# Rotary partners of queries and keys: transfers between partitions in place of a matrix product

## The chip, the cores and the metric

The kernel runs on one core of one Trainium2 chip. The metric is the device time in microseconds (us) of one launch. Lower is better. The five engines are called by their names here: TensorE (PE in the profile), VectorE (DVE), ScalarE (ACT), GpSimd (POOL) and SyncE (SP), which only issues transfers. A queue that issues transfers is written SPq, ACTq or POOLq in the profile.

## The reference

One step of a streaming encoder with two layers, for 256 new frames of one stream (prompt) and 32 frames of another (sample, with 512 cached frames). Each layer is a half-step feed-forward, a mixer and a second half-step feed-forward. The mixer projects its input once into all of its parts: gated convolution inputs a and g, queries q, keys k, values v, and the queries, key and head weights of an indexer. The indexer picks, for every query, the keys that it may attend to (top 64 of the prompt, top 136 of the sample). Queries and keys of both kinds are rotated first:

```python
def apply_rope(x, cos, sin):
    half = x.shape[-1] // 2
    ...
    x1 = x[..., :half].astype(jnp.float32)
    x2 = x[..., half:].astype(jnp.float32)
    return jnp.concatenate([x1 * c - x2 * s, x2 * c + x1 * s], axis=-1).astype(x.dtype)
```

A head has 64 dimensions, so each dimension needs its partner 32 dimensions away.

## The kernel before, in words

Everything is held transposed: features on the 128 partitions, the T = 288 frames of both groups along the free dimension. A projection column block of 128 features is a **unit**: 24 matmuls of 128x128 by 128x288, three for each of eight feature chunks, since a float32 weight is split into a high and a low part. SP loads 256 columns at a time into one of two slots of `raw`; ScalarE makes the high part `whi` (`split_hi`, L426 to L432), the low part `wlo` is made by GpSimd in the mixer (`split_lo`, L1119 to L1123) and by VectorE elsewhere; TensorE multiplies (`triple`, L1192 to L1196). Four slots of `whi` and `wlo` make ScalarE and GpSimd run up to four units ahead.

The mixer's 24 units come in the order indexer queries (0 to 3), a (4 to 7), g (8 to 11), q (12 to 15), k (16 to 19), v (20 to 23). Their weights are loaded in steps of four units. Every engine runs its own list of instructions in order, written out by hand, and waits on semaphores.

The stretch that matters here lies between the g units and the first attention logits:

- **SP** (`block.sync`): when the convolution inputs are there it issues `replicate(0)`, sixteen copies from `ext` to `rep` (L341 to L346), then `in_step(m, 5, ...)`, the two loads of the v weights (L320), then `replicate(1)`, sixteen more, then the loads of `w_out`.
- **ScalarE** (`mixer`, from L542): `split_next(k)` splits unit k + 4. Its loop at L603 splits units 17 to 23. Then come `save_sample_keys` (small copies of the sample's new keys, each behind a rotation total, L606), `save_proj` (values out of PSUM, L545) and the split of the first `w_out` unit.
- **VectorE** (L1011 to L1030): 17 rounds of top-k (`top_round`, L938). In rounds 9 to 16 it does `qk_products(r - 9)`, in rounds 11 to 16 `qk_total(r - 11)`, so the total of a head pair is due two rounds after its products. Behind the rounds stand four masks for the sample (L1026), then the last two totals.
- **TensorE** (L1439 to L1458): the q, k and v units, with `qk_partner` after most of them; then, once all totals are done, the logits of four heads (`logits(0)`, L1497), the last v unit and the other four heads.

A rotation of a head pair (128 partitions, two heads), k = 0 to 7 for four pairs of q and four of k, is in the kernel before: VectorE writes `ropa` = source x cosR and `ropb` = source x sinR (L901, L902), both from PSUM to SBUF, TensorE multiplies `ropb` by a signed permutation matrix `swap` into the source's PSUM bank (L1342), and VectorE adds `ropa` (L906):

```python
dve.tensor_tensor(ropa[rows, k % 3, :], src, cos[rows, :], ALU.mult).then_inc(rope_prod, 1)
dve.tensor_tensor(ropb[rows, k % 3, :], src, sin[rows, :], ALU.mult).then_inc(rope_prod, 1)
...
pe.matmul(bank(b), swap[:], ropb[:, k % 3, :], start=True, stop=True).then_inc(rope_mm, 1)
...
dve.tensor_tensor(tile, ropa[:, k % 3, :], bank(b), ALU.add).then_inc(rope_done, 1)
```

`ropa` and `ropb` have three slots. `rope_done` counts 13 totals per layer: the indexer's key, its four query pairs, then the eight pairs of q and k. The indexer's rotations use the same helpers and stay as they are.

Of the kernel before, what the change touches and what calls it, by code (L numbers as in the profile page):

```python
# [15 lines left out]
ALU = mybir.AluOpType  # L16
# [6 lines left out]
T = SEQ + DEC  # L23
# [63 lines left out]
def build(nc, ins, consts, outs):  # L87
    (y_prompt, y_sample, prompt_k, prompt_v, prompt_ki, prompt_conv,
     sample_k, sample_v, sample_ki, sample_conv) = outs
    with ExitStack() as ctx:  # L90
# [113 lines left out]


        const_in = sem("const_in")
        ident_in = sem("ident_in")
        taps_in = sem("taps_in")
        taps_T = sem("taps_T")
# [38 lines left out]
        state_in = sem("state_in")  # L248
        cos_ready = sem("cos_ready")
        rope_mm = sem("rope_mm")  # L250
        rope_prod = sem("rope_prod")
        rope_done = sem("rope_done")
        wi_T = sem("wi_T")
# [164 lines left out]
        def _(act):  # L418
# [123 lines left out]
            def mixer(m, s):  # L542
# [57 lines left out]
                gate(2)  # L600
                split_next(Q)
                gate(3)
                for k in range(Q + 1, V):  # L603
                    split_next(k)

                def save_sample_keys(hp):  # L606
                    act.wait_ge(rope_done, 13 * m + 9 + hp + 1)
# [1 line left out]
                                   ACT.Copy).then_inc(kTs_ready, 1)  # L609

                save_sample_keys(0)
                save_sample_keys(1)
                save_proj(V, 4)
                split_next(V)
                save_sample_keys(2)
                save_sample_keys(3)
                def save_conv(ct):
# [142 lines left out]
        def _(dve):  # L760
# [76 lines left out]
            def ffn(f, s, g, hq_next, g_next):  # L837
                u = ffn_unit(f)

                def up_step(i, first):  # L840
                    if first:
                        split_quad(u + 4, i, 0)
                        split_quad(u + 4, i, 1)
                        rms_x(s)
                    b0 = (4, 5, 7, 3) if first else (0, 1, 2, 3)
                    for j in range(2):
                        dve.wait_ge(w_used, u + 4 * i + j + 1)
                        dve.tensor_tensor(sil[:, j * T:(j + 1) * T], bank(b0[j]), rinv[:], ALU.mult).then_inc(gr_ready, 1)  # L848
# [24 lines left out]
                ud = u + U_UP  # L873
                clear_acc(s)

                def down_step(i, last):
                    for d in range(2):
                        for j in range(6):
                            c = 4 * i + 2 * d + j - 4
                            if j >= 4 and c < KD - 1:  # L880
                                add_sq(s, c, j - 4)
                            jj = 6 * d + j + 4
                            r, half = divmod(jj % 12, 2)
                            if jj < 12 or i == 0 or not (last or jj == 15):
                                split_lo(ud + 12 * i + jj, r % 2, jj % 4, half, PARTS[r % 3] if jj < 12 else 8)

                down_step(0, False)
                if f % 2 == 0:
                    dve.wait_ge(tail_hi, f // 2 + 1)
                    dve.tensor_tensor(wtlo[:], wtail[:], wthi[:].bitcast(F32), ALU.subtract).then_inc(tail_lo, 1)  # L890
                down_step(1, f == 2 * DEPTH - 1)
                residual(s, g, hq_next, g_next)

            def mixer(m, s, g, hq_next, g_next):
# [7 lines left out]
                    dve.tensor_tensor(ropb[rows, k % 3, :], src, sin[rows, :], ALU.mult).then_inc(rope_prod, 1)  # L902

                def rope_total(k, tile, b):
                    dve.wait_ge(rope_mm, 13 * m + k + 1)
                    dve.tensor_tensor(tile, ropa[:, k % 3, :], bank(b), ALU.add).then_inc(rope_done, 1)  # L906

                def index_products(k):
# [4 lines left out]
                    rope_total(1 + k, proj[:, (QI + k) * T:(QI + k + 1) * T], (6, 7, 5, 6)[k])  # L913

                def qk_products(k):
                    dve.wait_ge(w_used, u + Q + k + 1)
                    rope_products(5 + k, bank(PROJ_BANK[(Q + k) // 4] + k % 4), cosR, sinR)

                def qk_total(k):
                    rope_total(5 + k, proj[:, (Q + k) * T:(Q + k + 1) * T], PROJ_BANK[(Q + k) // 4] + k % 4)  # L920

                def glu_gate(k):
                    dve.wait_ge(w_used, u + G + k + 1)
# [29 lines left out]
                            mine[o] = n_chain[0]  # L953

                if m == 0:
                    dve.wait_ge(const_in, 16 * 4)
# [4 lines left out]
                index_products(0)  # L961
                index_products(1)
                rms_x(s)
                dve.wait_ge(rope_mm, 13 * m + 1)
# [153 lines left out]
        def _(pool):  # L1118
# [43 lines left out]
            for m in range(DEPTH):  # L1162
# [12 lines left out]
                if m:  # L1175
                    pool.wait_ge(rope_done, 13 * m)
                pool.tensor_tensor(cosR[:], cosT[:], rinv[:], ALU.mult).then_inc(cos_ready, 1)
                pool.tensor_tensor(sinR[:], sinT[:], rinv[:], ALU.mult).then_inc(cos_ready, 1)
                with pool.Fori(1, 6) as i:
                    step(u + 4, i)  # L1180
# [10 lines left out]
        def _(pe):  # L1191
# [135 lines left out]
            def mixer(m, s, hq):  # L1327
# [111 lines left out]
                def qk_partner(k):  # L1439
                    partner(5 + k, PROJ_BANK[(Q + k) // 4] + k % 4)  # L1440
# [5 lines left out]
                qk_partner(0)  # L1446
                in_unit(Q + 3, 7)
                qk_partner(1)
                for k in range(4):
                    pe.wait_ge(u_ready, 4 * m + k + 1)  # L1450
                    in_unit(K + k, k)
                    qk_partner(2 + k)
                pe.wait_ge(rope_done, 13 * m + 6)
                in_unit(V, 4)
                qk_partner(6)
                pe.wait_ge(rope_done, 13 * m + 7)
                in_unit(V + 1, 5)
                qk_partner(7)  # L1458
                def conv(ct):

                    pe.wait_ge(rep_in[ct // 2], 256 * (m + 1))
# [227 lines left out]
```

## Time and profile before

| | |
|---|---|
| median of 3 runs (lowest to highest) | 1290.49 us (1287.89 to 1292.38) |
| the profiled execution, its own time | 1291.38 us |
| its span, first to last instruction | 1289.5 us |
| TensorE busy | 1241.2 us (96%) |
| VectorE, ScalarE, GpSimd busy | 788.0 us (61%), 605.8 us (47%), 195.8 us (15%) |
| mean granted TensorE clock | 0.987 of full speed |
| chain that ended last, by engine | PE 79%, DVE 13%, ACT 3%, issue 2%, SPq 2%, DMA 1% |

A busy share is the time in which an engine had an instruction running, over the whole span. A timeline lists instructions in order of time, with the time from the start of the span and the duration; a number behind x says how many are merged into one row, and brackets give the engine's idle time before it and what ended it. In these rows one float32 matmul of L1342 counts as two. The chain that ended last follows the work back from the last instruction, at each step to what released it. The time of a transfer counts from its issue to its landing.

### The profile page before, as it was taken

Reading aid. Unit: us, or ns where it says so; the run is one execution under the profiler, and the core shown is the slowest. Engines: PE = TensorE matmul, PEld = TensorE weight load, DVE = VectorE, ACT = ScalarE, POOL = GpSimd, SP = SyncE. Lnnn points to the kernel's source line nnn. Section 1 sums busy time; section 2 is a strip of 40 time slices with the busy share of each in tenths; the row PEclk is TensorE's granted clock in tenths of the full one; section 3 lists DMA queues with packets and bytes.
Section 4 is the critical chain, followed back from the end, with each engine's and each line's share of the span. In section 5 each row is a group of like instructions: output and inputs, shape, how many; then the busy total and the mean of one; then the engine's idle time right before and its main releaser. Section 6 shows DMA issues by size and latency. Waiting matters only on the chain.

```text
span 1289.5 us, 24677 instructions
## 1 busy us (share of the span) xinstructions
PE 1241.2 (96%) x9557; PEld 1178.9 (91%) x9557; DVE 788.0 (61%) x1424; ACT 605.8 (47%) x1002; POOL 195.8 (15%) x134
## 2 busy tenths in 40 slices
PE   5999999999988999999989999999999799999997
PEld 4999999989857899999989999998996599999997
DVE  3676654679534776664486665448992557766543
ACT  3544444453447654444355444445424755444442
POOL 5000000265600200000040000006554001000000
PEclk9999999999988999999999999999999899999998
DMA  6454644535711355545435545454382043545451
GB/s 187 132 179 157 192 158 151 192 99 144 215 45 62 122 166 165 161 163 172 156 99 169 189 163 174 163 172 164 99 223 95 22 131 128 188 163 163 147 175 42
DMA packets 186101, 189.83 MB, mean 147 GB/s; under 512 B 9348, under 2 KB 181644, under 8 KB 186030
## 3 DMA queue, kind: packets, MB, share of 16 engines
q1 hardware_dynamic: 185230, 188.20, 46.0%
q8 instruction: 51, 0.84, 0.3%
q0 software_dynamic: 416, 0.51, 0.2%
q10 hardware_dynamic: 384, 0.13, 0.0%
q14 instruction: 20, 0.16, 0.0%
HBM read 179.21 MB, written 3.93 MB: 142 GB/s over the span
## 4 chain that ended last, share of the span: by engine, by line
PE 79%; DVE 13%; ACT 3%; issue 2%; SPq 2%; DMA 1%; DVEq 0%; ACTq 0%
PE ps L1194 24%; PE ps L1196 23%; PE ps L1195 23%; PE ps L1471 3%; DVE x L817 2%; DVE hl L782 2%; DVE score L950 2%; SPq L345 2%; DVE m L948 2%; DVE upd L809 2%; DVE wlo L772 1%; ACT whi L431 1%; PE ps L1342 1%; DMA raw<-in_w_out 1%; PE ps L1618 1%
## 5 line engine op out<-in xcount | busy, mean ns | idle before, releaser
L1194 PE MATMUL ps<-hh,wlo 128*128 128x288 f32 x1920 | 579.4, 302 | 15.1 <-DVE hl L782 6.3
L1195 PE MATMUL ps<-hl,whi 128*128 128x288 f32 x1920 | 569.3, 297 | 0.0
L1196 PE MATMUL ps<-hh,whi 128*128 128x288 f32 x1920 | 567.5, 296 | 0.0
L772 DVE TENSOR_TENSOR wlo<-raw,whi 128x1024 fp32r<-128x1024 f32 (+1 forms) x285 | 342.2, 1202 | 315.3 <-ACT whi L431 311.9
L431 ACT ACTIVATE whi<-raw 128x1024 fp32r<-128x1024 f32 (+1 forms) x336 | 347.3, 1036 | 299.1 <-PE ps L1196 252.0
L1194 PEld LDWEIGHTS ps<-hh,wlo 128*128 128x128 f32 x1920 | 362.9, 189 | 23.0 <-issue 11.5
L1195 PEld LDWEIGHTS ps<-hl,whi 128*128 128x128 f32 x1920 | 363.4, 189 | 1.3
L1196 PEld LDWEIGHTS ps<-hh,whi 128*128 128x128 f32 x1920 | 364.3, 190 | 0.0
L1122 POOL TENSOR_TENSOR wlo<-raw,whi 128x1024 fp32r<-128x1024 f32 x51 | 122.0, 2405 | 684.2 <-ACT whi L431 684.1
L1194 PE MATMUL ps<-ghi,wlo 128*128 128x288 f32 x704 | 208.4, 296 | 0.0
L1195 PE MATMUL ps<-glo,whi 128*128 128x288 f32 x704 | 207.7, 295 | 0.0
L1196 PE MATMUL ps<-ghi,whi 128*128 128x288 f32 x704 | 207.0, 294 | 0.0
L1196 PEld LDWEIGHTS ps<-ghi,whi 128*128 128x128 f32 x704 | 132.6, 188 | 0.0
L1195 PEld LDWEIGHTS ps<-glo,whi 128*128 128x128 f32 x704 | 132.1, 188 | 0.0
L1194 PEld LDWEIGHTS ps<-ghi,wlo 128*128 128x128 f32 x704 | 131.9, 187 | 0.0
L481 ACT ACTIVATE sil<-sil 128x288 f32<-128x288 f32 x88 | 38.8, 445 | 153.0 <-DVE sil L848 153.0
L488 ACT ACTIVATE ghi<-gt 128x288 f32 (+1 forms) x88 | 39.1, 445 | 33.4 <-DVE gt L865 27.2
L861 DVE TENSOR_TENSOR gt<-ps,rinv 128x288 f32<-128x288 f32 x88 | 40.0, 454 | 20.1 <-PE ps L1196 20.1
L848 DVE TENSOR_TENSOR sil<-ps,rinv 128x288 f32<-128x288 f32 x88 | 39.7, 454 | 15.4 <-PE ps L1196 13.9
L1136 POOL TENSOR_TENSOR accx<-accx,sq 128x288 f32<-128x288 f32 x48 | 41.7, 870 | 27.1 <-ACT sq L448 25.2
L865 DVE TENSOR_TENSOR gt<-gt,sil 128x288 f32<-128x288 f32 x88 | 40.3, 458 | 3.0
L464 ACT ACTIVATE ysq<-ps 128x288 f32<-128x288 f32 x48 | 19.8, 412 | 46.6 <-PE ps L1196 46.6
(195 smaller groups left out, 927.2 us busy)
## 6 DMA issues: line engine op xcount, KB each, us to landing
raw<-in_ffn_w_up SPq DMA_DIRECT2D x88, 1024.0 KB, 5.1
raw<-in_ffn_w_down SPq DMA_DIRECT2D x32, 1024.0 KB, 5.0
raw<-in_w_in SPq DMA_DIRECT2D x24, 1024.0 KB, 5.2
raw<-in_ffn_w_down SPq DMA_DIRECT2D x16, 768.0 KB, 4.2
raw<-in_w_out SPq DMA_DIRECT2D x8, 1024.0 KB, 6.1
rep<-ext SPq DMA_DIRECT2D x64, 86.5 KB, 3.5
kc<-in_cache_k SPq DMA_DIRECT2D x2, 1024.0 KB, 8.4
vc<-in_cache_v SPq DMA_DIRECT2D x2, 1024.0 KB, 10.4
```

Of the source, the lines that this page charges most:

```text
L431: act.activation(whi[:, split_slot, 0:n, :], raw[:, raw_slot, 0:n, half * P:(half + 1) * P], ACT.Copy).then_inc(hi_ready, 1)
L481: act.activation(sil[:, j * T:(j + 1) * T], sil[:, j * T:(j + 1) * T], ACT.Silu).then_inc(silu_ready, 1)
L488: act.activation(ghi[:, bass.ds((2 * i + j) * T, T)], gt[:, j * T:(j + 1) * T], ACT.Copy).then_inc(ghi_ready, 1)
L772: dve.tensor_tensor(wlo[:, split_slot, 0:n, :], raw[:, raw_slot, 0:n, cols], whi[:, split_slot, 0:n, :].bitcast(F32), ALU.subtract).then_i ...
L848: dve.tensor_tensor(sil[:, j * T:(j + 1) * T], bank(b0[j]), rinv[:], ALU.mult).then_inc(gr_ready, 1)
L861: dve.tensor_tensor(gt[:, j * T:(j + 1) * T], bank(b0[2 + j]), rinv[:], ALU.mult).then_inc(up_ready, 1)
L865: dve.tensor_tensor(gt[:, j * T:(j + 1) * T], gt[:, j * T:(j + 1) * T], sil[:, j * T:(j + 1) * T], ALU.mult).then_inc(gt_ready, 1)
L1122: pool.tensor_tensor(wlo[:, split_slot, :, :], raw[:, raw_slot, :, cols], whi[:, split_slot, :, :].bitcast(F32), ALU.subtract).then_inc(lo ...
L1136: pool.tensor_tensor(accx[:], accx[:], sq[:, c % 2, :], ALU.add).then_inc(accx_ready, 1)
L1194: pe.matmul(out, wlo[:, slot, k, :], hi, start=start, stop=False)
L1195: pe.matmul(out, whi[:, slot, k, :], lo, start=False, stop=False)
L1196: return pe.matmul(out, whi[:, slot, k, :], hi, start=False, stop=stop)
```

## The change

The rotations of q and k no longer use TensorE. VectorE writes `ropb` = source x sinR first, where sinR now carries the signs, and then multiplies the source by cosR in place in PSUM. ScalarE waits for the first of these products and issues four transfers of 32 partitions each (32 x 288 float32), which copy `ropb` to `ropa` with the halves of each head exchanged. VectorE waits for the four transfers and adds `ropa` to the PSUM bank. The slot's semaphore `swap_in` counts 64 per exchange. On ScalarE, exchange k stands behind the split of a given unit: exchanges 0 to 5 behind units 18 to 23, exchange 6 behind the first `save_sample_keys`, exchange 7 behind the split of the first `w_out` unit. The indexer still multiplies by `swap`, whose signs are squared away once, and the rows of `sinT` are negated once; `signs_ready` counts these three instructions.

```
--- before.py
+++ after.py
@@ -204,6 +204,7 @@
 
 
         const_in = sem("const_in")
+        signs_ready = sem("signs_ready")
         ident_in = sem("ident_in")
         taps_in = sem("taps_in")
         taps_T = sem("taps_T")
@@ -248,6 +249,7 @@
         state_in = sem("state_in")
         cos_ready = sem("cos_ready")
         rope_mm = sem("rope_mm")
+        swap_in = [sem(f"swap_in{j}") for j in range(3)]
         rope_prod = sem("rope_prod")
         rope_done = sem("rope_done")
         wi_T = sem("wi_T")
@@ -600,8 +602,17 @@
                 gate(2)
                 split_next(Q)
                 gate(3)
+                def exchange(k):
+
+                    act.wait_ge(rope_prod, 2 * (13 * m + k) + 1)
+                    for b in range(4):
+                        act.dma_start(ropa[32 * b:32 * b + 32, k % 3, :],
+                                      ropb[32 * (b ^ 1):32 * (b ^ 1) + 32, k % 3, :]).then_inc(swap_in[k % 3], 16)
+
                 for k in range(Q + 1, V):
                     split_next(k)
+                    if k >= Q + 2:
+                        exchange(5 + k - Q - 2)
 
                 def save_sample_keys(hp):
                     act.wait_ge(rope_done, 13 * m + 9 + hp + 1)
@@ -609,9 +620,11 @@
                                    ACT.Copy).then_inc(kTs_ready, 1)
 
                 save_sample_keys(0)
+                exchange(11)
                 save_sample_keys(1)
                 save_proj(V, 4)
                 split_next(V)
+                exchange(12)
                 save_sample_keys(2)
                 save_sample_keys(3)
                 def save_conv(ct):
@@ -872,6 +885,12 @@
                     up_step(i, False)
                 ud = u + U_UP
                 clear_acc(s)
+                if f == 0:
+
+                    dve.wait_ge(const_in, 16 * 4)
+                    dve.tensor_tensor(swap[:], swap[:], swap[:], ALU.mult).then_inc(signs_ready, 1)
+                    for r in (slice(32, 64), slice(96, 128)):
+                        dve.tensor_scalar(sinT[r, :], sinT[r, :], -1.0, None, ALU.mult).then_inc(signs_ready, 1)
 
                 def down_step(i, last):
                     for d in range(2):
@@ -902,7 +921,7 @@
                     dve.tensor_tensor(ropb[rows, k % 3, :], src, sin[rows, :], ALU.mult).then_inc(rope_prod, 1)
 
                 def rope_total(k, tile, b):
-                    dve.wait_ge(rope_mm, 13 * m + k + 1)
+                    dve.wait_ge(rope_mm, 5 * m + k + 1)
                     dve.tensor_tensor(tile, ropa[:, k % 3, :], bank(b), ALU.add).then_inc(rope_done, 1)
 
                 def index_products(k):
@@ -913,11 +932,19 @@
                     rope_total(1 + k, proj[:, (QI + k) * T:(QI + k + 1) * T], (6, 7, 5, 6)[k])
 
                 def qk_products(k):
+                    src = bank(PROJ_BANK[(Q + k) // 4] + k % 4)
                     dve.wait_ge(w_used, u + Q + k + 1)
-                    rope_products(5 + k, bank(PROJ_BANK[(Q + k) // 4] + k % 4), cosR, sinR)
+                    dve.wait_ge(rope_done, 13 * m + 5 + k - 2)
+                    dve.tensor_tensor(ropb[:, (5 + k) % 3, :], src, sinR[:], ALU.mult).then_inc(rope_prod, 1)
+                    dve.tensor_tensor(src, src, cosR[:], ALU.mult).then_inc(rope_prod, 1)
 
                 def qk_total(k):
-                    rope_total(5 + k, proj[:, (Q + k) * T:(Q + k + 1) * T], PROJ_BANK[(Q + k) // 4] + k % 4)
+                    slot = (5 + k) % 3
+                    uses = [j for j in range(5, 13) if j % 3 == slot]
+                    dve.wait_ge(swap_in[slot], 64 * (m * len(uses) + uses.index(5 + k) + 1))
+                    dve.wait_ge(rope_prod, 2 * (13 * m + 5 + k) + 2)
+                    dve.tensor_tensor(proj[:, (Q + k) * T:(Q + k + 1) * T], bank(PROJ_BANK[(Q + k) // 4] + k % 4),
+                                      ropa[:, slot, :], ALU.add).then_inc(rope_done, 1)
 
                 def glu_gate(k):
                     dve.wait_ge(w_used, u + G + k + 1)
@@ -953,7 +980,7 @@
                             mine[o] = n_chain[0]
 
                 if m == 0:
-                    dve.wait_ge(const_in, 16 * 4)
+                    dve.wait_ge(signs_ready, 3)
                 else:
                     dve.wait_ge(late_out, 16 * 4 * m)
                 dve.wait_ge(tail_done, m + 1)
@@ -961,7 +988,7 @@
                 index_products(0)
                 index_products(1)
                 rms_x(s)
-                dve.wait_ge(rope_mm, 13 * m + 1)
+                dve.wait_ge(rope_mm, 5 * m + 1)
                 dve.tensor_tensor(kiT[:], bank(5), rinv[:], ALU.mult).then_inc(rope_done, 1)
                 index_total(0)
                 index_products(2)
@@ -1175,6 +1202,8 @@
                 if m:
                     pool.wait_ge(rope_done, 13 * m)
                 pool.tensor_tensor(cosR[:], cosT[:], rinv[:], ALU.mult).then_inc(cos_ready, 1)
+                if m == 0:
+                    pool.wait_ge(signs_ready, 3)
                 pool.tensor_tensor(sinR[:], sinT[:], rinv[:], ALU.mult).then_inc(cos_ready, 1)
                 with pool.Fori(1, 6) as i:
                     step(u + 4, i)
@@ -1436,26 +1465,18 @@
                 for k in range(4):
                     pe.wait_ge(proj_saved, 8 * m + k + 1)
                     in_unit(G + k, k)
-                def qk_partner(k):
-                    partner(5 + k, PROJ_BANK[(Q + k) // 4] + k % 4)
-
                 pe.wait_ge(kTs_ready, 8 * m + 4)
                 in_unit(Q, 4)
                 in_unit(Q + 1, 5)
                 in_unit(Q + 2, 6)
-                qk_partner(0)
                 in_unit(Q + 3, 7)
-                qk_partner(1)
                 for k in range(4):
                     pe.wait_ge(u_ready, 4 * m + k + 1)
                     in_unit(K + k, k)
-                    qk_partner(2 + k)
                 pe.wait_ge(rope_done, 13 * m + 6)
                 in_unit(V, 4)
-                qk_partner(6)
                 pe.wait_ge(rope_done, 13 * m + 7)
                 in_unit(V + 1, 5)
-                qk_partner(7)
                 def conv(ct):
 
                     pe.wait_ge(rep_in[ct // 2], 256 * (m + 1))
```

## Rows read from the trace of the kernel before

**Rows 1.** Chain that ended last, 308 to 350 us, by line.

```profile
by line: PE ps L1194 23.3%; PE ps L1196 22.7%; PE ps L1195 22.7%; PE ps L1342 9.9%; PE ps L1471 7.9%; PE ps L1497 4.8%; DVE score L950 1.8%; DVE m L948 1.5%; DVE score L1019 1.2%; DVE ext L932 1.0%; DVE ps L929 0.9%; DVE ropb L902 0.9%; DVE
```

**Rows 2.** PE timeline, layer 0: start, duration, engine, line, operation, out<-in, count.

```profile
315.42 0.65 PE L1342 MATMUL ps<-ropb,swap 128*128 128x288 f32 x2
...
319.09 0.65 PE L1342 MATMUL ps<-ropb,swap 128*128 128x288 f32 x2
...
341.18 1.08 PE L1497 MATMUL ps<-kTs,proj 64*32 64x512 f32 x8
```

**Rows 3.** DVE timeline, layer 0.

```profile
318.77 0.71 DVE L948 MAX8 m<-score 32x8 f32<-32x544 f32 x1
...
320.22 0.43 DVE L901 TENSOR_TENSOR ropa<-ps,cosR 128x288 f32<-128x288 f32 x1
...
320.95 0.43 DVE L906 TENSOR_TENSOR proj<-ropa,ps 128x288 f32<-128x288 f32 x1
...
331.39 6.45 DVE L1026 TENSOR_SCALAR maskS<-score 32x544 f32<-32x544 f32 x4
...
337.87 0.82 DVE L906 TENSOR_TENSOR proj<-ropa,ps 128x288 f32<-128x288 f32 x2
...
347.91 0.50 DVE L1054 TENSOR_SCALAR prob<-prob,stat 128x544 f32<-128x544 f32 x1
```

**Rows 4.** ACT timeline, layer 0; in brackets the idle time before and its releaser.

```profile
315.68 1.06 ACT L431 ACTIVATE whi<-raw 128x1024 fp32r<-128x1024 f32 x1 [3.60 <-PE ps L1196]
...
326.08 2.01 ACT L431 ACTIVATE whi<-raw 128x1024 fp32r<-128x1024 f32 x2 [9.34 <-DMA raw<-in_w_in]
...
339.24 1.06 ACT L431 ACTIVATE whi<-raw 128x1024 fp32r<-128x1024 f32 x1 [4.88 <-DMA raw<-in_w_out]
...
340.45 0.39 ACT L548 ACTIVATE proj<-ps 128x288 f32<-128x288 f32 x1
```

**Rows 5.** SP queue's timeline, layer 0.

```profile
308.94 10.71 SPq L345 DMA_DIRECT2D rep<-ext  x16
...
319.70 2.21 SPq L320 DMA_DIRECT2D raw<-in_w_in  x2
```

**Rows 6.** POOL timeline, layer 0.

```profile
327.22 9.87 POOL L1122 TENSOR_TENSOR wlo<-raw,whi 128x1024 fp32r<-128x1024 f32 x4 [8.00 <-ACT whi L431]
```

**Rows 7.** DMA issues on the ACT and SP timelines, at the start and in layer 0.

```profile
1.23 0.44 ACTq L721 DMA_DIRECT2D prow<-in_ffn_norm_pre  x1
...
0.75 0.45 SPq L350 DMA_DIRECT2D xrow<-in_x_prompt  x1
...
439.00 0.47 SPq L365 DMA_DIRECT2D out<-krow  x1
```

**Rows 8.** Issue to landing: out<-krow (min/median/max), rep from 309 us, rep from 326 us.

```profile
DMA to landing us min/median/max: 2.6/2.7/2.8
...
rep<-ext SPq DMA_DIRECT2D x11, 86.5 KB, 2.1
...
rep<-ext SPq DMA_DIRECT2D x11, 86.5 KB, 4.9
```

**Rows 9.** ACT (two) and PE (one) timelines, layer 1.

```profile
954.15 2.01 ACT L431 ACTIVATE whi<-raw 128x1024 fp32r<-128x1024 f32 x2 [8.73 <-DMA raw<-in_w_in]
...
968.75 1.06 ACT L431 ACTIVATE whi<-raw 128x1024 fp32r<-128x1024 f32 x1 [5.70 <-DMA raw<-in_w_out]
...
970.19 1.09 PE L1497 MATMUL ps<-kTs,proj 64*32 64x512 f32 x8 [0.26 <-ACT kTs L608]
```

**Rows 10.** Stretch: us, PE busy, PEclk, DMA share, GB/s; then three chain pieces after it.

```profile
394.00:396.00 2.00, 1.08 (x12) 0.64 0.00 0
...
396.44 0.58 PE ps L1194
...
401.10 0.24 PE ps L1194
...
401.84 0.13 PE ps L1195
```

More of the change, by code:

```diff
@@ L206, in build @@
         const_in = sem("const_in")
+        signs_ready = sem("signs_ready")
         ident_in = sem("ident_in")
@@ L250, in build @@
         rope_mm = sem("rope_mm")
+        swap_in = [sem(f"swap_in{j}") for j in range(3)]
         rope_prod = sem("rope_prod")
@@ L602, in mixer, with exchange @@
                 gate(3)
+                def exchange(k):
+                    act.wait_ge(rope_prod, 2 * (13 * m + k) + 1)
+                    for b in range(4):
+                        act.dma_start(ropa[32 * b:32 * b + 32, k % 3, :],
+                                      ropb[32 * (b ^ 1):32 * (b ^ 1) + 32, k % 3, :]).then_inc(swap_in[k % 3], 16)
                 for k in range(Q + 1, V):
                     split_next(k)
+                    if k >= Q + 2:
+                        exchange(5 + k - Q - 2)
                 def save_sample_keys(hp):
@@ L611, in mixer @@
                 save_sample_keys(0)
+                exchange(11)
                 save_sample_keys(1)
@@ L614, in mixer @@
                 split_next(V)
+                exchange(12)
                 save_sample_keys(2)
@@ L874, in ffn @@
                 clear_acc(s)
+                if f == 0:
+                    dve.wait_ge(const_in, 16 * 4)
+                    dve.tensor_tensor(swap[:], swap[:], swap[:], ALU.mult).then_inc(signs_ready, 1)
+                    for r in (slice(32, 64), slice(96, 128)):
+                        dve.tensor_scalar(sinT[r, :], sinT[r, :], -1.0, None, ALU.mult).then_inc(signs_ready, 1)
                 def down_step(i, last):
@@ L904, in rope_total @@
                 def rope_total(k, tile, b):
-                    dve.wait_ge(rope_mm, 13 * m + k + 1)
+                    dve.wait_ge(rope_mm, 5 * m + k + 1)
                     dve.tensor_tensor(tile, ropa[:, k % 3, :], bank(b), ALU.add).then_inc(rope_done, 1)
@@ L915, in qk_products @@
                 def qk_products(k):
+                    src = bank(PROJ_BANK[(Q + k) // 4] + k % 4)
                     dve.wait_ge(w_used, u + Q + k + 1)
-                    rope_products(5 + k, bank(PROJ_BANK[(Q + k) // 4] + k % 4), cosR, sinR)
+                    dve.wait_ge(rope_done, 13 * m + 5 + k - 2)
+                    dve.tensor_tensor(ropb[:, (5 + k) % 3, :], src, sinR[:], ALU.mult).then_inc(rope_prod, 1)
+                    dve.tensor_tensor(src, src, cosR[:], ALU.mult).then_inc(rope_prod, 1)
                 def qk_total(k):
-                    rope_total(5 + k, proj[:, (Q + k) * T:(Q + k + 1) * T], PROJ_BANK[(Q + k) // 4] + k % 4)
+                    slot = (5 + k) % 3
+                    uses = [j for j in range(5, 13) if j % 3 == slot]
+                    dve.wait_ge(swap_in[slot], 64 * (m * len(uses) + uses.index(5 + k) + 1))
+                    dve.wait_ge(rope_prod, 2 * (13 * m + 5 + k) + 2)
+                    dve.tensor_tensor(proj[:, (Q + k) * T:(Q + k + 1) * T], bank(PROJ_BANK[(Q + k) // 4] + k % 4),
+                                      ropa[:, slot, :], ALU.add).then_inc(rope_done, 1)
                 def glu_gate(k):
@@ L955, in mixer @@
                 if m == 0:
-                    dve.wait_ge(const_in, 16 * 4)
+                    dve.wait_ge(signs_ready, 3)
                 else:
@@ L963, in mixer @@
                 rms_x(s)
-                dve.wait_ge(rope_mm, 13 * m + 1)
+                dve.wait_ge(rope_mm, 5 * m + 1)
                 dve.tensor_tensor(kiT[:], bank(5), rinv[:], ALU.mult).then_inc(rope_done, 1)
@@ L1177, in _ @@
                 pool.tensor_tensor(cosR[:], cosT[:], rinv[:], ALU.mult).then_inc(cos_ready, 1)
+                if m == 0:
+                    pool.wait_ge(signs_ready, 3)
                 pool.tensor_tensor(sinR[:], sinT[:], rinv[:], ALU.mult).then_inc(cos_ready, 1)
@@ L1438, in mixer @@
                     in_unit(G + k, k)
-                def qk_partner(k):
-                    partner(5 + k, PROJ_BANK[(Q + k) // 4] + k % 4)
                 pe.wait_ge(kTs_ready, 8 * m + 4)
@@ L1445, in mixer @@
                 in_unit(Q + 2, 6)
-                qk_partner(0)
                 in_unit(Q + 3, 7)
-                qk_partner(1)
                 for k in range(4):
@@ L1451, in mixer @@
                     in_unit(K + k, k)
-                    qk_partner(2 + k)
                 pe.wait_ge(rope_done, 13 * m + 6)
                 in_unit(V, 4)
-                qk_partner(6)
                 pe.wait_ge(rope_done, 13 * m + 7)
                 in_unit(V + 1, 5)
-                qk_partner(7)
                 def conv(ct):
```

## The prediction

> **What bounds the kernel now.** I read the page first (engine shares, 40 slices), then, for the stretch in which queries and keys are made, the chain that ended last, and then one timeline per engine and queue. In 308 to 350 us (layer 0) the chain is TensorE almost alone: the three matmul lines of the weight units lead, and the swap product L1342 has a share of its own [rows 1]. On TensorE's timeline one unit with its swap takes 319.09 - 315.42 = 3.67 us [rows 2]. At full speed a matmul of the chain takes 0.13 us [rows 10], a unit of 24 about 3.2, so a swap costs TensorE 0.47. Sixteen are removed (eight per layer), 7.5 us in all: what the change could win if TensorE stayed the bound.
>
> It doesn't stay the bound, because of two queues that run in order. VectorE goes through a round of top-k per head pair: MAX8 at 318.77, the pair of products from 320.22, the total at 320.95 [rows 3]. That is 1.45 us for the round's picks, 0.73 for the products and 0.41 for a total (two took 0.82). The total at 320.95 belongs to head pair 2. Four masks follow at 331.39, the last two totals end at 338.7, and at 341.18 TensorE, which was busy until then, begins the attention logits [rows 2, 3]. So VectorE now has 2.5 us to spare, no more. ScalarE splits one weight unit after another: split of unit 19 at 315.68, then it stands idle for 9.34 us until the V weights have landed, splits of units 20 and 21 from 326.08 [rows 4]. The V weights are late because SP issues sixteen copies to rep first, 10.71 us from 308.94, and their load only at 319.70 [rows 5].
>
> **The change part by part.** *Swaps off TensorE*: 16 x 0.47 = 7.5 us less work there. TensorE would reach unit 20 some 3 us sooner, and there it waits: POOL makes the unit's low part in 9.87 / 4 = 2.47 us from 327.22, done at 329.7 [rows 6]. Whatever it saves is idle time ahead of the logits if these come later for another reason.
>
> *Products and totals on VectorE*: as many as before, of the same shape; only the sine product comes first, and the cosine product goes to PSUM. I cost this at nothing; bounds: 16 products a tenth of a us cheaper or dearer, under 2 us either way. The three set-up instructions (sign flips, square of swap) run once, behind the first feed-forward's up steps, at most 0.5 us each by the rows of bigger tiles [rows 3]; TensorE works there on weights split ahead, so nothing. Cover gone, it is 1.5 us. POOL's added wait for them has passed long before. On SP nothing is moved.
>
> *Exchanges on ScalarE*: four issues each. Issue times lie between 0.44 on ScalarE's queue and 0.47 for the 32-partition copy out of krow on SP, while the sixteen to rep (two runs per partition) are spaced 10.71 / 16 = 0.67 [rows 5, 7]. An exchange is one run on 32 partitions, nearest to krow: 0.5 with its gap, 2.0 us per exchange; bounds 1.8 and 2.7. Issue to landing is 2.6 to 2.8 for krow, 2.1 for rep in a quiet stretch, 4.9 for rep while the weights load [rows 8]. I take 2.6, so the last of the four lands 2.1 after an exchange has left ScalarE; bounds 1.6 and 4.4.
>
> The Trainium skill (DMA: Bandwidth & Descriptors, Anatomy of one DMA) gives, for the GpSimd path, a fixed 2.0 us and bytes over 436 GB/s, and under Rules for kernel authors it advises against copies below 64 KB. By that, as an estimate, 36.9 KB land in 2.1 us, and the sum below would be 2 us smaller.
>
> *The wait that this adds.* Exchanges 0 and 1 stand behind the splits of units 18 and 19, and are about in time. Exchange 2 stands behind the split of unit 20, that is behind the V weights. Head pair 2's sine product is ready by 316, two rounds before its total, but its transfer is issued only from 327.1 (326.08 and half of 2.01 [rows 4]). Behind the waiting ScalarE nothing else is queued that is due; but VectorE, in order, waits at total 2 with all later picks behind it. Layer 0:
> - Exchanges 2 to 5 alternate with the splits of units 21 to 23 on ScalarE: 327.1 + 4 x 2.0 + 3 x 1.0 = 338.1. The last lands at 340.2, total 5 ends at 340.6. (VectorE needs 1.45 + 0.73 + 0.41 = 2.6 per round, ScalarE 3.0, so ScalarE sets the pace.)
> - Exchange 6 runs before that and is hidden. After total 5 come two small copies (0.4 each, by the 0.39 row), the split of w_out's first unit (1.06, weights there since 339.24 [rows 4]) and exchange 7 (2.0): 344.4. It lands at 346.5; total 7 ends at 346.9, one more copy at 347.3. Then the logits can start: 347.3 against 341.18, **+6.1 us**.
> - The four masks run meanwhile. They took 6.45 us beside POOL's splits; a comparable TENSOR_SCALAR alone took 0.50 [rows 3, 6]. POOL is idle then, so I take 2.0, hidden under exchange 7. At 6.45 the logits would come 1.0 later.
>
> Layer 1 [rows 9]: V weights' first split ends at 954.15 + 1.0; + 11.0 = 966.2 for exchange 5, total 5 at 968.7; copies, split, exchange 7 until 972.55; total 7 and copy at 975.45 against logits at 970.19, **+5.3 us**. Behind the logits TensorE's order is fixed (V's last unit, logits, convolution), so the shift goes to the end whole.
>
> *Clock.* TensorE would be idle some 8 us ahead of the logits, from the end of V's third unit (329.7 + 3 x 3.2 = 339.3). In the sparse softmax stretch before w_out the granted clock fell: in 394 to 396 us TensorE was busy for 1.08 of 2 us and the clock was 0.64 [rows 10]. It then ran at 1.2 GHz: pieces from 396.44 to 401.3 took 0.24 us where they take 0.13 after [rows 10]. Half of that 4.9 us is lost, 2.5. Eight us without a matmul are sparser than that, so I add 2.5 per layer, **+5.0**; bounds 0 and 6.
>
> Sum: 6.1 + 5.3 + 5.0 = 16.4 us. The profiled execution took 1291.38 us (span 1289.5), 0.9 above the median of the runs; 1307.8 on its own scale, **1307** on that of the median.
>
> Bounds per layer: five exchanges on the path give -1.0 to +3.5, two landings -1.0 to +4.6, masks 0 to +1.0. All low and no clock loss: 1291 + 11.4 - 4.0 = 1298. All high is +36, to which I give little.
>
> **The rivals.** *Clock holds*: the same delays, TensorE at 2.4 GHz after the gap. For: none of my rows shows one long gap right behind a busy stretch; the one fall that they show came where TensorE was half idle. Against: a gap of 8 us is sparser still. Then +11.4, 1302.
>
> *The two issuing queues hold each other up*: exchanges 0 and 1 fall into SP's run of copies to rep. If an issue on one queue stops the other, eight issues of 0.47 put the V load off by 3.8 us per layer, and all behind it: +24, 1314. Against: at the start ScalarE's issue at 1.23 took 0.44 and SP's at 0.75 took 0.45 while both queues were issuing [rows 7], no longer than krow's alone. In the Trainium skill (Perfetto Trace Analysis, DMA Instruction — HWDGE) a sequencer takes a lock on one shared descriptor generator before it generates; the rows at the start show no such loss.
>
> *Faster*: the exchanges are in time. That is decided at one place: whether total 2 waits for the V weights. If they came by 317, when ScalarE is done with unit 19, POOL's low part would be there by 321, VectorE would stay in step, and TensorE would bound the stretch as it does now, without its swaps: -7.5, 1283. Against: the load is issued at 319.70 in program order [rows 5].
>
> *The change doesn't do what it says*: the swaps go, but their time becomes a wait at POOL's split and VectorE's delay is absorbed by the faster masks (6.45 to 2.0) and its 2.5 us of spare time: no change, 1291. Against: that covers 7 us, and total 2 alone comes 10 us late (331.3 against 320.95).
>
> **How the numbers follow.** Forecast with clock loss 0.52; clock holds 0.22; queues hold each other up 0.14; faster 0.07; no change 0.05. 0.3%, about 4 us, is what a measurement of this kernel can tell from no change. So faster 0.07, same 0.05, slower 0.88. The range takes the first three cases with their bounds, and leaves out the last two and the pile-up of highs: 1297 to 1318.
>
> **What would show it.** Right: in the profile after, L1342 has 8 products instead of 24 (16 rows for 48); VectorE's longest wait in the stretch is for a DMA into ropa, some 9 us at the third total; TensorE idles 7 to 9 us ahead of L1497's first row, and the clock there reads below 1; the four masks take near 2 us. Wrong: totals in step with the rounds, or V weights landing much sooner or later than 326 us. Then the order of the issues, not the exchange, would be what I misread.

## The result and the profile after

The changed kernel takes 1312.42 us (median of 4 runs, 1308.21 to 1313.27); the kernel before, run beside it, took 1291.33 (median of 4). The ratio is 1.0164, 95% interval 1.0144 to 1.0184: slower by 21 us. The profiled execution is the shortest of the four, 1308.21 us (span 1306.4), 16.8 above that of before; the sum stood at 1307.8 on its scale. Shares and chain of the page after, and its transfers (KB each, median us from issue to landing):

```profile
PE 1236.9 (95%) x9525; PEld 1175.4 (90%) x9525; DVE 780.2 (60%) x1427; ACT 605.6 (46%) x1002; POOL 194.9 (15%) x134
...
PE 76%; DVE 13%; DMA 4%; ACT 3%; issue 2%; SPq 2%; ACTq 1%; DVEq 0%
...
ropa<-ropb ACTq DMA_DIRECT2D x64, 36.0 KB, 4.2
```

TensorE's share of the chain fell from 79% to 76%, DMA's rose from 1% to 4%. The kernel takes longer although TensorE has less work (1236.9 us busy). The chain of 308 to 350 us by line tells where; it answers to [rows 1]:

```profile
by line: DMA ropa<-ropb 33.0%; SPq L347 24.1%; DMA raw<-in_w_in 13.4%; ACTq L609 9.2%; issue 5.4%; PE ps L1518 4.6%; DVE proj L946 3.3%; ACT whi L433 3.0%; DVE m L975 1.5%; DVE ropb L938 1.0%; DVE ps L939 0.9%; ACT kTs L619 0.6%; DVE score 
```

Four fifths of the stretch now belong to transfers and their issue (33.0 + 24.1 + 13.4 + 9.2), where TensorE's three matmul lines had 68.7% before [rows 1]. The steps, first on the SP queue's timeline of after (as [rows 5]) and ScalarE's (as [rows 4]):

```profile
307.75 11.17 SPq L347 DMA_DIRECT2D rep<-ext  x16
318.96 1.30 SPq L322 DMA_DIRECT2D raw<-in_w_in  x2
```

```profile
310.04 2.61 ACTq L609 DMA_DIRECT2D ropa<-ropb  x4
...
313.24 2.60 ACTq L609 DMA_DIRECT2D ropa<-ropb  x4
324.59 1.06 ACT L433 ACTIVATE whi<-raw 128x1024 fp32r<-128x1024 f32 x1 [10.32 <-DMA raw<-in_w_in]
324.60 2.67 ACTq L609 DMA_DIRECT2D ropa<-ropb  x4
...
332.56 1.06 ACT L433 ACTIVATE whi<-raw 128x1024 fp32r<-128x1024 f32 x1 [1.52 <-PE ps L1225]
334.98 2.44 ACTq L609 DMA_DIRECT2D ropa<-ropb  x4
...
343.30 0.23 ACT L619 ACTIVATE kTs<-proj 128x32 f32<-128x32 f32 x1 [4.31 <-DVE proj L946]
343.39 0.52 ACTq L609 DMA_DIRECT2D ropa<-ropb  x1
```

The V weights are issued behind sixteen copies to rep, as before; ScalarE waits 10.32 us for them. The exchange queued behind that split (exchange 2, from 324.60) is issued 8.8 us after exchange 1 had left ScalarE (313.24 + 2.60 = 315.84), though its product had been made at 314.1. VectorE's timeline of after, as [rows 3]:

```profile
317.51 0.46 DVE L946 TENSOR_TENSOR proj<-ps,ropa 128x288 f32<-128x288 f32 x1 [0.47 <-DMA ropa<-ropb]
...
332.69 0.46 DVE L946 TENSOR_TENSOR proj<-ps,ropa 128x288 f32<-128x288 f32 x1 [12.55 <-DMA ropa<-ropb]
...
334.51 0.43 DVE L938 TENSOR_TENSOR ropb<-ps,sinR 128x288 f32<-128x288 f32 x1
...
342.81 0.46 DVE L946 TENSOR_TENSOR proj<-ps,ropa 128x288 f32<-128x288 f32 x1 [1.91 <-DMA ropa<-ropb]
343.18 1.76 DVE L1053 TENSOR_SCALAR maskS<-score 32x544 f32<-32x544 f32 x4
...
347.13 0.46 DVE L946 TENSOR_TENSOR proj<-ps,ropa 128x288 f32<-128x288 f32 x1 [1.70 <-DMA ropa<-ropb]
```

Total 1 (317.51) waited 0.47 us, total 2 (332.69) 12.55; in layer 1 total 2 waited 12.18. TensorE's timeline of after, the wait for POOL at unit 20 and the logits of layers 0 and 1 (as [rows 2, 9]), and its windows (stretch, its length in us, PE busy, granted clock, DMA share, GB/s):

```profile
328.22 0.37 PE L1223 MATMUL ps<-hh,wlo 128*128 128x288 f32 x1 [2.31 <-POOL wlo L1149]
...
348.00 1.96 PE L1518 MATMUL ps<-kTs,proj 64*32 64x512 f32 x8 [9.95 <-ACT kTs L619]
...
983.80 1.95 PE L1518 MATMUL ps<-kTs,proj 64*32 64x512 f32 x8 [7.99 <-ACT kTs L619]
```

```profile
338.00:342.00 4.00, 0.05 (x1) 0.90 1.11 320
342.00:346.00 4.00, 0.00 (x0) 0.50 0.21 54
...
348.00:350.00 2.00, 2.00 (x17) 0.50 0.03 8
```

TensorE stands idle for 9.95 us ahead of the logits, the clock reads 0.50 (1.2 GHz) in the gap, and the eight logits take 1.96 us where [rows 2] has 1.08. From the first copy to rep to the logits the stretch took 341.18 - 308.94 = 32.24 us before and 348.00 - 307.75 = 40.25 after: +8.0, and in layer 1 the same way +7.7.

Last the landings (rows of the transfers of after issued in 309.9 to 316, 324 to 327.2 and 343 to 346 us):

```profile
ropa<-ropb ACTq DMA_DIRECT2D x8, 36.0 KB, 2.2
...
ropa<-ropb ACTq DMA_DIRECT2D x4, 36.0 KB, 6.1
...
ropa<-ropb ACTq DMA_DIRECT2D x4, 36.0 KB, 1.9
```

The same 36 KB land in 2.2 us beside the copies to rep alone (DMA share 0.75 in 310 to 316 us), in 6.1 where the V weights (1 MB a piece) and the second run of copies keep the DMA engines full (shares of 1.08 to 1.12 from 322 to 332 us), and in 1.9 with next to nothing beside them.

### The profile page after: what moved, and what is told of

Read it like the earlier page. It is cut to its first block, busy times and chain, and to the rows that moved or that the text cites. A ratio compares the mean times of both kernels' runs of the same rounds, so it can differ in the third digit from the quotient of the medians.

```text
span 1306.4 us, 24696 instructions
## 1 busy us (share of the span) xinstructions
PE 1236.9 (95%) x9525; PEld 1175.4 (90%) x9525; DVE 780.2 (60%) x1427; ACT 605.6 (46%) x1002; POOL 194.9 (15%) x134
## 4 chain that ended last, share of the span: by engine, by line
PE 76%; DVE 13%; DMA 4%; ACT 3%; issue 2%; SPq 2%; ACTq 1%; DVEq 0%
PE ps L1223 23%; PE ps L1225 22%; PE ps L1224 22%; PE ps L1492 3%; DMA ropa<-ropb 2%; DVE x L830 2%; DVE hl L795 2%; DVE m L975 2%; SPq L347 2%; DVE score L977 2%; DVE upd L822 2%; ACT whi L433 1%; DVE wlo L785 1%; DMA raw<-in_w_in 1%; ACTq L609 1%
## 6 DMA issues: line engine op xcount, KB each, us to landing
rep<-ext SPq DMA_DIRECT2D x64, 86.5 KB, 4.4
```

## The experiments

**1. The transfers alone.** The swaps stay gone; exchanges and their wait go, and the total adds the own half's sine product. Left out: the exchange of the halves.

```diff
-                    if k >= Q + 2:
-                        exchange(5 + k - Q - 2)
...
-                exchange(11)
...
-                exchange(12)
...
-                    dve.wait_ge(swap_in[slot], 64 * (m * len(uses) + uses.index(5 + k) + 1))
...
-                                      ropa[:, slot, :], ALU.add).then_inc(rope_done, 1)
+                                      ropb[:, slot, :], ALU.add).then_inc(rope_done, 1)
```

> The changed kernel without its transfers: the total adds ropb as it stands, with no halves exchanged and no wait. Left out: the exchange of the halves. Theory (the loss is the wait for the transfers, and the way they are queued): VectorE stays in step with its rounds, no wait of 12 us at the third total; TensorE is stopped only by POOL's low part of unit 20, so the logits begin some 2 us sooner than in the kernel before. Time 1283 to 1290 us. Rival (the loss lies in the products made in place in PSUM or in the set-up): the time stays above 1300.

Measured: 1290.5 us (10 runs), before 1289.94; ratio 1.0 [0.9979, 1.0021]. VectorE's timeline (its masks now beside POOL's splits), TensorE's, and one window of TensorE:

```profile
328.41 8.08 DVE L1048 TENSOR_SCALAR maskS<-score 32x544 f32<-32x544 f32 x4
```

```profile
328.45 0.58 PE L1218 MATMUL ps<-hh,wlo 128*128 128x288 f32 x1 [2.16 <-POOL wlo L1144]
...
339.74 1.08 PE L1513 MATMUL ps<-kTs,proj 64*32 64x512 f32 x8
```

```profile
328.00:332.00 4.00, 3.55 (x15) 0.57 1.12 203
```

Without the transfers the whole loss is gone, so it is theirs. But taking the swaps off TensorE is worth nothing by itself, and the time lies half a us above the range expected: TensorE waits at unit 20 for the V weights' low part, and the first matmul behind that wait takes 0.58 us where 0.37 stood in after. The clock fell behind a 2.16 us wait (0.57 in 328 to 332 us, the last row).

**2. Order on ScalarE.** Exchanges 1 to 5 ahead of the split of unit 20, which waits for the V weights.

```diff
-                    if k >= Q + 2:
-                        exchange(5 + k - Q - 2)
+                    if k == Q + 2:
+                        exchange(5)
+                    if k == Q + 3:
+                        for n in range(6, 11):
+                            exchange(n)
+                    if k == Q + 4:
+                        exchange(11)
+                    if k == Q + 5:
+                        exchange(12)
```

> Same transfers, other order on ScalarE: exchanges 1 to 5 stand ahead of the split of unit 20, so ahead of the wait for the V weights, exchange 6 behind that split and exchange 7 behind the next. Theory (it is the place in ScalarE's queue, behind the V weights): the third total comes near 321 us in layer 0, VectorE waits at most 2 us per round, the logits begin at 339 to 342 against 348 in the changed kernel; 1285 to 1293 us, about the kernel before. Rival (the transfers are too slow in themselves, at 0.63 us per issue and 4 to 6 us to landing, wherever they stand): VectorE still waits several us in each of five rounds and the time stays above 1300.

Measured: 1295.64 us (6 runs); ratio 1.0043 [1.0026, 1.006]. ScalarE's timeline, then TensorE's:

```profile
313.93 14.79 ACTq L609 DMA_DIRECT2D ropa<-ropb  x20
328.82 1.06 ACT L433 ACTIVATE whi<-raw 128x1024 fp32r<-128x1024 f32 x1 [13.86 <-issue]
```

```profile
332.44 0.58 PE L1228 MATMUL ps<-hh,wlo 128*128 128x288 f32 x1 [6.01 <-POOL wlo L1154]
```

With each kernel set against before on its own chip, the loss falls from 21.1 us (1312.42 - 1291.33) to 5.7 (1295.64 - 1289.94): some 15 of the 21 us come back with nothing changed but the order of one queue. That is less than the theory expected, and still far below the rival's 1300. What is left has turned round: now the split stands behind the exchanges and TensorE waits 6.01 us for its low part, where it waited 2.16 in experiment 1. Of the difference, 2.4 us are the split's place in the queue (the first V load was issued at 320.32 and landed in 6.1 us, at 326.4; the split ran at 328.82); the load itself landed 1.6 us later than in experiment 1 (issued at 319.29, landed in 5.5).

**3. What moves the data beside them.** SP's second run of copies to rep goes behind the first two loads of w_out.

```diff
-                    replicate(1)
                     u = mix_unit(m) + U_IN
...
+                        if i == 0:
+                            replicate(1)
```

> The changed kernel, only SP's second run of sixteen copies to rep is issued behind the first two w_out loads, so that little else is in flight when exchanges 2 to 5 are issued. If the landings are long because of that traffic: 2 to 3 us to landing for exchanges 2 to 5 instead of 4 to 7, the logits 3 to 4 us sooner per layer, 1302 to 1307 us. If the landing time belongs to the exchanges themselves, or only the order on ScalarE counts: landings as before and 1309 to 1315 us.

Measured: 1312.0 us (4 runs); ratio 1.0168 [1.014, 1.0196], as after. VectorE's timeline (totals 2 and 6), and the transfers issued in 324.8 to 327.3 and 339 to 343 us:

```profile
328.73 0.46 DVE L947 TENSOR_TENSOR proj<-ps,ropa 128x288 f32<-128x288 f32 x1 [8.79 <-DMA ropa<-ropb]
...
344.98 0.46 DVE L947 TENSOR_TENSOR proj<-ps,ropa 128x288 f32<-128x288 f32 x1 [3.61 <-DMA ropa<-ropb]
```

```profile
ropa<-ropb ACTq DMA_DIRECT2D x4, 36.0 KB, 2.6
...
rep<-ext SPq DMA_DIRECT2D x7, 86.5 KB, 5.0
ropa<-ropb ACTq DMA_DIRECT2D x5, 36.0 KB, 5.1
```

Without the second run of copies, beside the tail of the V weights alone, exchange 2 landed in 2.6 us, and total 2 ran 4 us sooner. But the copies moved came back beside exchanges 6 and 7 (the last two rows, 5.1 us), and the logits began at 347.95 as in after, so the 3 to 4 us per layer that were expected did not come. A landing saved at one place was lost at the next.

**4. The clock in the gap.** TensorE multiplies ones into unused PSUM columns where it would idle ahead of the logits.

```diff
                 in_unit(V + 2, 6)
+                for _ in range(32):
+                    pe.matmul(bank(6, lo=384, n=P), ones[:], ident[:], start=True, stop=True)
```

> The changed kernel with 32 products of a matrix of ones put into TensorE's gap ahead of the logits (about 7.2 us of 8 to 10, into unused columns of a PSUM bank). Theory (the granted clock falls in the gap and V's last unit then runs at 1.2 GHz): the clock reads 1.0 at the logits, their eight products take 1.1 us instead of 1.96, and 2 to 2.5 us per layer come back: 1307 to 1309 us. Rival (the clock costs nothing on the path): no change, 1311 to 1314 us.

Measured: 1309.74 us (4 runs); ratio 1.0155 [1.0127, 1.0183], which overlaps that of after. TensorE's windows in it:

```profile
346.00:350.00 4.00, 2.49 (x26) 1.00 0.13 37
350.00:354.00 4.00, 4.00 (x38) 1.00 0.00 0
384.00:390.00 6.00, 5.79 (x36) 0.72 0.01 3
402.00:410.00 8.00, 6.69 (x38) 0.57 0.01 2
```

In layer 0 the clock holds at 1.00 through the logits, where after reads 0.50. But it falls at 384 to 390 us, where after reads 1.00, and the stretch from the logits to the convolution's output is as long as in after (95.4 against 95.5 us): nothing was gained there. In layer 1 the products ended too soon: TensorE still waited 3.46 us, and the logits took 1.68 us. The time lies between the theory's range and the rival's; whether filling such a gap gives time back stays open.

**5 and 6. Who bounds the stretch.** SP loads the V weights ahead of the first run of copies to rep and two of w_out ahead of the second; TensorE runs V's last unit ahead of the logits. Experiment 5 does this without swaps and without transfers (as experiment 1, with the halves not exchanged), experiment 6 in the kernel before.

```diff
+                    in_step(m, 5, 4 * 2 * STRIP)
                     sp.wait_ge(u_ready, 4 * m + 4)
...
                     replicate(0)
-                    in_step(m, 5, 4 * 2 * STRIP)
-                    replicate(1)
...
+                        if i == 0:
+                            replicate(1)
...
+                pe.wait_ge(rope_done, 13 * m + 9)
+                in_unit(V + 3, 7)
                 pe.wait_ge(rope_done, 13 * m + 13)
                 pe.wait_ge(kTs_ready, 8 * m + 8)
                 logits(0)
-                in_unit(V + 3, 7)
```

> As the first experiment (no transfers, halves not exchanged, total adds ropb as it stands), with another order on two engines: SP issues the V weights ahead of the first sixteen copies to rep, and the first two w_out loads ahead of the second sixteen; TensorE does V's last unit ahead of the logits. Theory (without the swaps the stretch is bound by SP's order: V weights, then w_out weights; that is why taking the swaps off TensorE gained nothing): TensorE no longer waits at unit 20, the clock doesn't fall there, the swaps' 3.7 us per layer show: 1280 to 1285 us. Rival (TensorE's work is not what bounds the stretch in any order, VectorE's rounds are): 1287 to 1292.

> The kernel before (swaps on TensorE), with the same order on SP and TensorE as the ceiling run. It shows what belongs to the order alone. Theory: TensorE was the bound in this stretch and had its V weights 0.9 us ahead of need, so no change: 1288 to 1292 us. Rival (the order alone shortens the stretch): 1283 to 1287.

Measured, with before at 1289.66 beside them: experiment 5 1283.71 us (4 runs), ratio 0.9946 [0.9929, 0.9963]; experiment 6 1289.39 (10 runs), ratio 0.9998 [0.9987, 1.0009]. The SP queue's timeline of experiment 5, and TensorE's:

```profile
311.53 6.64 SPq L322 DMA_DIRECT2D raw<-in_w_in  x2
318.29 11.14 SPq L347 DMA_DIRECT2D rep<-ext  x16
```

```profile
339.66 1.08 PE L1514 MATMUL ps<-kTs,proj 64*32 64x512 f32 x8
```

The V weights are issued at 311.53 where after has 318.96, and TensorE has no wait at unit 20. Only now do the swaps' 7.5 us show, 5.95 of them. The order without removing the swaps brings nothing (experiment 6), nor does removing them in the old order (experiment 1). Each was hidden behind the other. Which of the three moves (V weights, w_out loads, V's last unit) does it was not separated.

**7. The change in that order**, with exchanges 6 and 7 also ahead of the key copies and the split of w_out.

```diff
-                save_sample_keys(0)
                 exchange(11)
+                exchange(12)
+                save_sample_keys(0)
                 save_sample_keys(1)
                 save_proj(V, 4)
                 split_next(V)
-                exchange(12)
```

> The changed kernel with that order on SP and TensorE, and on ScalarE exchanges 6 and 7 ahead of the key copies and of the w_out split. Theory (the loss was the V weights ahead of exchange 2 in ScalarE's queue, and the w_out weights ahead of exchange 7): the third total near 323 us in layer 0, the logits at 338 to 341 with V's last unit behind them already, 1281 to 1288 us, faster than the kernel before. Rival (the landing of the transfers beside the loads, 4 to 6 us, keeps VectorE late in every round): the logits at 344 or later, 1293 to 1300 us.

Measured: 1295.21 us (10 runs); ratio 1.0042 [1.0026, 1.0059]. VectorE's timeline (totals 2 and 6) and the transfers issued in 328.5 to 337.4 us:

```profile
326.27 0.46 DVE L947 TENSOR_TENSOR proj<-ps,ropa 128x288 f32<-128x288 f32 x1 [3.06 <-DMA ropa<-ropb]
...
342.19 0.46 DVE L947 TENSOR_TENSOR proj<-ps,ropa 128x288 f32<-128x288 f32 x1 [4.22 <-DMA ropa<-ropb]
```

```profile
raw<-in_w_out SPq DMA_DIRECT2D x2, 1024.0 KB, 8.4
rep<-ext SPq DMA_DIRECT2D x10, 86.5 KB, 7.8
ropa<-ropb ACTq DMA_DIRECT2D x12, 36.0 KB, 6.4
```

The wait at total 2 shrank from 12.55 to 3.06 us, but total 6 waits 4.22: twelve transfers landed in 6.4 us beside the w_out loads. Against before on its own chip the loss is 5.5 us (1295.21 - 1289.66), so this order gave back some 15.5 of 21 us, about as much as experiment 2; the gain that the theory expected did not come, and the landings are long, as the rival had it.

**8 and 9. A quiet queue.** As 7, and SP holds the w_out loads and the second run of copies until all totals of the layer are done. ScalarE's w_out splits go behind the softmax, GpSimd's next convolution weights ahead of its last split. Experiment 9 is the kernel before in that order.

```diff
+                    sp.wait_ge(rope_done, 13 * m + 13)
                     for i in range(2):
...
-                split_next(V)
...
-                split_next(V + 1)
...
-                split_next(V + 2)
...
+                split_next(V)
+                split_next(V + 1)
```

> As the changed kernel with the new order on SP, ScalarE and TensorE, and besides SP issues the w_out loads and the second sixteen copies to rep only when all thirteen totals are done, so that exchanges 5 to 7 have nothing beside them; ScalarE's w_out splits stand behind the softmax of the sample, GpSimd's behind the third convolution weights. Theory (what is left of the loss is the landing time of the transfers beside SP's loads and copies): exchanges 5 to 7 land in 2 to 3 us instead of 6 to 7, the logits begin at 338 to 341 in layer 0, 1282 to 1288 us. Rival (VectorE's rounds or the later w_out loads bind now): the landings fall but the time stays at 1290 to 1297 us.

> The kernel before, swaps on TensorE, in that same order of SP, ScalarE, GpSimd and TensorE. If TensorE's work bounds the stretch there, the order changes little: 1287 to 1292 us. If it comes out as fast as the kernel with transfers in this order, then any gain of that one belongs to the order and not to the transfers.

Measured: experiment 8 1285.13 us (6 runs, 1278.31 to 1289.65), ratio 0.995 [0.993, 0.9969], 0.5% faster than before beside it (1289.25); experiment 9 1290.33 (11 runs), ratio 1.0004 [0.9991, 1.0017]. In experiment 8, VectorE's total 7, the transfers issued in 328 to 336 us, and TensorE where logits and convolution begin and at the convolution's third block; last, the convolution's begin in before:

```profile
338.70 0.46 DVE L948 TENSOR_TENSOR proj<-ps,ropa 128x288 f32<-128x288 f32 x1 [2.08 <-DMA ropa<-ropb]
```

```profile
ropa<-ropb ACTq DMA_DIRECT2D x11, 36.0 KB, 2.3
```

```profile
339.57 0.66 PE L1520 MATMUL ps<-kTs,proj 64*32 64x512 f32 x4
...
341.99 0.74 PE L1494 MATMUL ps<-rep,wconv 128*32 128x318 f32 x8 [0.35 <-DVE stat L1074]
...
356.51 3.76 PE L1494 MATMUL ps<-rep,wconv 128*32 128x318 f32 x28 [2.06 <-DMA rep<-ext]
```

```profile
346.72 0.74 PE L1471 MATMUL ps<-rep,wconv 128*32 128x318 f32 x8
```

Landing went from 6.4 to 2.3 us, total 7 from 344.95 to 338.70. The convolution begins at 341.99 where before it began at 346.72, and the same order with the swaps on TensorE (experiment 9) took 5.2 us more, so the transfers do pay. The profiled execution, the slowest of the six (1289.65 us), kept little of it, because the copies to rep that were held back are now late: at the convolution's third block TensorE waits 2.06 us for them (356.51), the clock reads 0.82 in 354 to 358 and 0.75 in 358 to 362 us, and behind that block 0.9 us of the 4.7 are left (362.61 against 363.53). In layer 1 the convolution begins at 970.68 against 975.73 (both from the start of the span) and its third block waits 1.63 us.

The medians side by side (each ratio above is against runs of before on the same chip, whose medians lay between 1289.25 and 1291.33):

| | old order | V weights first | V weights first and quiet queue |
|---|---|---|---|
| swaps on TensorE | 1291.33 | 1289.39 | 1290.33 |
| neither swaps nor transfers | 1290.5 | 1283.71 | |
| transfers | 1312.42 | 1295.21 | 1285.13 |

## Why the prediction was right, point by point

**The swaps' time gains nothing**: right, and shown by experiments 1, 5 and 6. L1371 in after has 16 rows where L1342 had 48, TensorE then waits 2.31 us at unit 20 (some 3 were forecast), and the bound behind it is SP's order.

**Exchange 2 stands behind the V weights**: right, and the largest part; experiment 2 gave back some 15 of 21 us with that order alone. ScalarE got to it at 324.60, not 327.1: SP's run of copies began 1.2 us sooner in after, and the issue starts beside the split and not behind it.

**Issue 2.0 us**: too little. An exchange takes 2.44 to 2.67 in layer 0 and up to 2.96 in layer 1; most single issues take 0.61. The nearest row was that of copies to rep at 0.67, the upper bound, not krow's 0.47.

**Landing 2.6 us, two on the path**: the step that failed most. The median was 4.2, exchange 2's 6.1, above even the bound of 4.9 that the row for rep under load [rows 8] had given. Three landings stood on the path: exchange 2 (issue from 324.60, total at 332.69), exchange 5 (issue from 334.98, total at 342.81) and exchange 7 (343.39, 347.13).

**"ScalarE sets the pace"**: wrong. ScalarE came to the split ahead of exchange 5 at 332.56 and then had to wait (issue from 334.98), because the product for it was begun only at 334.51, behind the late total 2. VectorE's order and the landing set the pace: total 2, picks, product 5, issue, landing, total 5, key copy (343.30), exchange 7, total 7. The delay was +8.0 and +7.7 us for the 6.1 and 5.3 forecast.

**Masks 2.0 us**: right, 1.76 with POOL idle, against 6.45 before [rows 3] and 8.08 in experiment 1, both beside POOL's splits. The row of 0.50 by which it was priced was not quite alone: it ran from 347.91, and one of POOL's splits ended at 348.03. The Trainium skill (SBUF — State Buffer, SBUF: two separate sides) says that VectorE in its two-port modes and GpSimd lock each other out of a port pair for a whole instruction. The times fit that, 1.76 against 8.08, but no run here shows in which mode the masks ran.

**Clock +5.0**: the fall came where it was forecast (0.50 in the gap), its price did not. From the first logits to the second layer 0 took 6.02 us, some 1.55 more than before. From the logits to the convolution's output (out<-crow, issued at 437.7 us before and 443.5 after) layer 0 was 1.0 us shorter than before, with one of two later falls in before (0.51 and 0.63 in 374 to 382 us) absent, and layer 1 was 4.1 longer. By milestones the 16.9 us of span are: 1.2 less ahead of the stretch, +8.0, -1.0, +0.15 between the layers, +7.7, +4.1, and 0.8 less at the end. So delays gave 15.7 where 11.4 were forecast, and all else 1.2 where the clock was to give 5.0: two errors that nearly cancel, so it was luck that the sum came within half a us of the profiled execution. The other three runs, 1311.84 to 1313.27 us, had mean clocks of 0.974 to 0.976 where the profiled one had 0.980; why they differ is not settled.

**The rivals.** *Clock holds*: it fell. *The queues hold each other up*: SP's run of sixteen copies took 11.17 us with eight issues beside it and 10.71 before, 0.46 more for the 3.8 that the rival asked; and in experiment 1, with no exchange beside it, the same run took 11.12. So the rows show next to no price of the shared lock that the Trainium skill describes (Perfetto Trace Analysis, DMA Instruction — HWDGE); the median of 1312.42 lies near the rival's 1314 for another reason. *Faster if the V weights came by 317*: the place was right. With them issued at 311.53 and the transfers taken out, the time was 1283.71 for the rival's 1283 (5.95 us below before beside it, for 7.5); with the transfers in, the loads beside them must go too (experiments 7 and 8). *No change*: the masks did get faster, but VectorE's delay was more than they and its spare time could take up (total 2 at 332.69, for 320.95 before [rows 3]).

## What to carry to other kernels

A transfer that takes work off the busy engine costs what its queue holds ahead of it: look at what the issuing engine waits for before the issue, and count a landing on the path once per round that depends on it. Price the landing by a row with the same traffic beside it: here 2.2 us became 6.1. Holding other transfers back to clear the way moves the wait to whoever needs those: here the convolution waited 2.06 us for its copies. And an engine that looks like the bound is worth relieving only together with whatever stands just behind it; here removing the swaps and reordering SP each gave nothing, and both together 5.95 us.

## What the runs showed of the hardware

- **An issue does not wait for the activation ahead of it.** On ScalarE the split began at 324.59 and the exchange queued behind it at 324.60. The forecast had put it a whole split later, at the half of a row of two.
- **Small transfers are slow where the DMA engines are full.** 36 KB on a queue of their own landed in 2.2 us beside copies of 86.5 KB alone, in 6.1 and 6.4 beside such copies and loads of 1 MB together, and in 1.9 to 2.3 with little or nothing beside them. The Trainium skill (DMA: Bandwidth & Descriptors, Issuing engines are not separate DMA queues) says that transfers of all queues run on the same engines and interleave. The rows agree (6.1 us for 36 KB): ScalarE's queue gave no way past SP's transfers.
- **The clock falls move.** In experiment 1 the matmul behind a wait of 2.16 us ran slow (0.58 us), in after the one behind 2.31 did not (0.37 us; the granted clock was 1.00 in 328 to 330 us). In experiment 4 a filled gap kept 1.00 and a stretch some 35 us later lost it. In this kernel the price of one gap did not forecast the total.
